# First projection with the weights stationary and three or four turned token tiles moving

**Profiler page.** How to read it: one execution, slowest core, us unless ns; L and a number is a source line. 1 busy time by engine, 2 the same in 40 slices (tenths; PEclk the granted TensorE clock), 3 DMA queues, 4 the chain that set the end, 5 groups by cost and what they waited for, 6 DMA issues and landing times. The chain is left out here.

```text
span 2550.3 us, 40834 instructions
## 1 busy us (share of the span) xinstructions
PE 2270.2 (89%) x15669; PEld 2084.0 (82%) x15669; DVE 1252.0 (49%) x1469; ACT 923.6 (36%) x1115; POOL 764.7 (30%) x881
## 2 busy tenths in 40 slices
PE   7997899999964699996099999999999999999980
PEld 5886587878753688885099999999999999999980
DVE  4332343425338356664645555555555555555543
ACT  3221445352623122221134444444444444444422
POOL 0000000000012667772354234444323344432003
PEclk9999899999975799998599999999999999999995
DMA  5554776777566345553346666676666666666637
GB/s 200 164 160 133 235 255 231 260 254 250 196 215 224 115 156 173 168 170 106 100 140 203 198 186 196 202 210 201 200 190 187 200 203 200 206 202 184 190 87 282
DMA packets 337379, 486.65 MB, mean 191 GB/s; under 512 B 24852, under 2 KB 261482, under 8 KB 335264
## 3 DMA queue, kind: packets, MB, share of 16 engines
q1 hardware_dynamic: 323104, 437.40, 52.4%
q0 software_dynamic: 10752, 35.79, 6.7%
q10 hardware_dynamic: 3456, 12.58, 1.3%
HBM read 385.44 MB, written 100.27 MB: 190 GB/s over the span
## 5 line engine op out<-in xcount | busy, mean ns | idle before, releaser
L1749 DVE TENSOR_TENSOR p_w_lo<-p_raw,p_w_hi 128x2048 fp32r<-128x2048 f32 x189 | 433.7, 2294 | 224.2 <-ACT p_w_hi L1707 224.2
L1707 ACT CAST p_w_hi<-p_raw 128x2048 fp32r<-128x2048 f32 x189 | 360.3, 1906 | 0.0
L71 PE MATMUL p_ps<-p_w_hi,p_t_hi 128*128 128x512 f32 x816 | 333.8, 409 | 29.1 <-DVE p_w_lo L669 18.9
L72 PE MATMUL p_ps<-p_w_lo,p_t_hi 128*128 128x512 f32 x816 | 325.2, 398 | 0.0
L73 PE MATMUL p_ps<-p_w_hi,p_t_lo 128*128 128x512 f32 x816 | 324.4, 398 | 0.0
L71 PE MATMUL p_G<-p_x_hi,p_w_hi 128*128 128x258 f32 x1024 | 292.0, 285 | 1.4 <-DVE p_x_lo L1753 1.4
L1929 POOL TENSOR_SCALAR p_hot<-lane,q_t 86x96 bf16<-86x96 f32 x366 | 292.5, 815 | 0.0
L71 PE MATMUL p_U<-p_x_hi,p_w_hi 128*128 128x258 f32 x1024 | 291.3, 284 | 0.0
L73 PE MATMUL p_G<-p_x_hi,p_w_lo 128*128 128x258 f32 x1024 | 289.8, 283 | 0.0
L72 PE MATMUL p_G<-p_x_lo,p_w_hi 128*128 128x258 f32 x1024 | 289.3, 283 | 0.0
L73 PE MATMUL p_U<-p_x_hi,p_w_lo 128*128 128x258 f32 x1024 | 288.8, 282 | 0.0
(11 more groups left out here) (285 smaller groups left out, 4658.7 us busy)
## 6 DMA issues: line engine op xcount, KB each, us to landing
p_raw<-in_w_gate SPq DMA_DIRECT2D x64, 1024.0 KB, 5.2
p_raw<-in_w_up SPq DMA_DIRECT2D x64, 1024.0 KB, 5.2
p_raw<-in_w_down SPq DMA_DIRECT2D x64, 1024.0 KB, 6.5
p_t_hi<-s_ht SPq DMA_DIRECT2D x68, 512.0 KB, 3.6
p_t_lo<-s_ht SPq DMA_DIRECT2D x68, 512.0 KB, 4.9
s_zq<-p_zs SPq DMA_DIRECT2D x68, 256.0 KB, 5.0
s_ht<-p_t_hi SPq DMA_DIRECT2D x17, 512.0 KB, 6.1
s_ht<-p_t_lo SPq DMA_DIRECT2D x17, 512.0 KB, 6.3
```

The source lines that it names most:

```text
L71: pe.matmul(out, a_hi, b_hi, start=start, stop=False)
L72: pe.matmul(out, a_hi, b_lo, start=False, stop=False)
L1707: act.copy(w_hi[i % 3][:], raw[:, i % 4]).then_inc(s["w_hi"], 1)
L1749: dve.tensor_tensor(w_lo[i % 3][:], raw[:, i % 4], f(w_hi[i % 3][:]), ALU.subtract).then_inc(s["w_lo"], 1)
```

**Starting point.**

| what | value |
|---|---|
| time, median of 3 | 2551.04 us (2546.78 to 2554.22) |
| the profiled execution's own time | 2552.13 us |
| its span | 2550.3 us |
| TensorE busy, whole span | 2270.2 us, 89% |
| VectorE, ScalarE, GpSimd busy | 49%, 36%, 30% |
| 120 to 160 us (first stage): TensorE busy, granted clock | 40.00 of 40 us, 1.00 |
| the same stretch: VectorE, ScalarE busy, share of the DMA engines | 13.68 us, 10.07 us, 0.52 |
| last busy instruction of the first stage; first transfer of the second issued | 244.1 us; 248.31 us |

**Task.**

```python
hs = jnp.concatenate([meta, x], axis=1)          # 16 + 2048 tokens of 1024
h = _rmsnorm(hs, norm1_g[l])
z = jnp.einsum('btd,dc->btc', h, w_in)
lru_x, lru_gate = z[..., :512], z[..., 512:1024] # the columns of the first stage
u = _centred_depthwise_conv(xb, conv_w, conv_b)  # along the tokens
y = (h_fwd + h_bwd) * jax.nn.gelu(gate)
```

**Modification.** The weights become the stationary operand and the turned tokens the moving one, in five runs of 3, 4, 4, 3 and 3 tiles. The first run leaves the 112 rows of padding out, so the products have 272, 512, 512, 384 and 384 columns. One product group gives 128 channels by the tokens of a run, which is `zl`'s layout, and it is stored from there; `turn_back` is gone. The turned tiles stand in two buffers of one run each. Three tiles are turned before the first product; run 0 works on six groups at once while the weights are split, in eight banks less two. The loops are written out. GpSimd's two scalar steps of the norm become one. The second stage reads `zl` without the padding, which it fills with zeros itself.

```diff
+    RUNS = [(0, 3), (3, 7), (7, 11), (11, 14), (14, 17)]
+    CT = 2 * LT
+    LEAD = 6
+    def width(r):
+        return (RUNS[r][1] - RUNS[r][0]) * P - (PAD if r == 0 else 0)
+    def turned_at(r, ct):
+        if r == 0:
+            return {0: [3], 1: [4], 6: [5], 7: [6]}.get(ct, [])
+        a, b = RUNS[r + 1] if r + 1 < len(RUNS) else (0, 0)
+        return [a + ct // 2] if ct % 2 == 0 and a + ct // 2 < b else []
...
-        t_hi, t_lo = ([mem.sb(f"p1_t_{x}{b}", [P, KC, P], F32R) for b in range(2)] for x in ("hi", "lo"))
-        zs = [mem.sb(f"p1_zs{b}", [P, D]) for b in range(2)]
-        zt = mem.sb("p1_zt", [P, 2, KC, P])
+        t_hi, t_lo = ([mem.sb(f"p1_t_{x}{b}", [P, KC, 4 * P], F32R) for b in range(2)] for x in ("hi", "lo"))
+        zt = [mem.sb(f"p1_zt{b}", [P, HALF]) for b in range(4)]
...
+                def store_z(r, ct):
+                    e = CT * r + ct
+                    taken(sp, e)
+                    first = RUNS[r][0] * P + (PAD if r == 0 else 0)
+                    sp.dma_start(dr["zl"][ct, :, first:first + width(r)], zt[e % 4][:, 0:width(r)]).then_inc(z_st[e % 4], 16)
...
                 for k in range(KC):
                     wait(act, w_ld[k % 4], 16 * (k // 4 + 1))
                     act.copy(w_hi[:, k, :], raw[:, k % 4, :]).then_inc(w_hi_ok, 1)
-                    if k in (3, 5):
-                        high(0, (k - 3) // 2)
-                squares(0, 2)
-                take(0, 0)
+                    if k < 3:
+                        high(k)
+                    if k in (1, 3, 5):
+                        squares(2 + k // 2)
...
                 for k in range(KC):
+                    if k < 3:
+                        low(k)
                     wait(dve, w_hi_ok, k + 1)
                     dve.tensor_tensor(w_lo[:, k, :], raw[:, k % 4, :], f(w_hi[:, k, :]), ALU.subtract).then_inc(w_lo_ok, 1)
-                    if k in (3, 5):
-                        low(0, (k - 3) // 2)
+                    if k in (1, 3, 5):
+                        normed(2 + k // 2)
...
+                def project(r, ct, k):
+                    start = PAD if r == 0 else 0
+                    cols, e = slice(start, start + width(r)), CT * r + ct
+                    return three(pe, ps[2 + e % 6][:, 0:width(r)], w_hi[:, k, ct * P:(ct + 1) * P], w_lo[:, k, ct * P:(ct + 1) * P],
+                                 t_hi[r % 2][:, k, cols], t_lo[r % 2][:, k, cols], k == 0, k == KC - 1)
+                for t in range(3):
+                    turn(t)
+                wait(pe, hi, 6)
+                wait(pe, lo, 6)
                 for k in range(KC):
                     wait(pe, w_lo_ok, k + 1)
+                    for ct in range(LEAD):
+                        last = project(0, ct, k)
+                        if k == KC - 1:
+                            last.then_inc(mm, 1)
+                    for t in turned_at(0, (k - 3) // 2) if k in (3, 5) else ():
+                        turn(t)
+                def slot(r, ct):
+                    e = CT * r + ct
+                    for t in turned_at(r, ct):
+                        if r or ct >= LEAD:
+                            turn(t)
+                    if e < LEAD:
+                        return
+                    if ct == 0:
+                        wait(pe, hi, 2 * RUNS[r][1])
+                        wait(pe, lo, 2 * RUNS[r][1])
+                    taken(pe, e - 6)
+                    for k in range(KC):
+                        last = project(r, ct, k)
+                    last.then_inc(mm, 1)
```

More of the change, by code:

```diff
@@ L90, in project_first, with run_of, place @@
 def project_first(nc, sem, io, dr, ident):
+    RUNS = [(0, 3), (3, 7), (7, 11), (11, 14), (14, 17)]
+    CT = 2 * LT
+    LEAD = 6
+    def run_of(t):
+        return next(r for r, (a, b) in enumerate(RUNS) if a <= t < b)
+    def place(t):
+        return (t - RUNS[run_of(t)][0]) * P
+    def width(r):
[5 more added lines that the diff above has]
+        return [a + ct // 2] if ct % 2 == 0 and a + ct // 2 < b else []
     with ExitStack() as ctx:
@@ L98, in project_first, with slots, taken, room @@
         g1 = mem.sb("p1_g1", [P, D])
-        xt, ht = mem.sb("p1_x", [P, 2, D]), [mem.sb(f"p1_h{b}", [P, D]) for b in range(2)]
+        xt, ht = [mem.sb(f"p1_x{b}", [P, D]) for b in range(3)], [mem.sb(f"p1_h{b}", [P, D]) for b in range(2)]
         junk = mem.sb("p1_junk", [P, D])
-        ssq, mean, rstd = (mem.sb(f"p1_{x}", [P, 2]) for x in ("ssq", "mean", "rstd"))
-        neg_half, inv_d, eps = (mem.sb(f"p1_{x}", [P, 1]) for x in ("neg_half", "inv_d", "eps"))
-        t_hi, t_lo = ([mem.sb(f"p1_t_{x}{b}", [P, KC, P], F32R) for b in range(2)] for x in ("hi", "lo"))
-        zs = [mem.sb(f"p1_zs{b}", [P, D]) for b in range(2)]
-        zt = mem.sb("p1_zt", [P, 2, KC, P])
+        ssq, mean, rstd = (mem.sb(f"p1_{x}", [P, NT]) for x in ("ssq", "mean", "rstd"))
+        neg_half = mem.sb("p1_neg_half", [P, NT])
+        t_hi, t_lo = ([mem.sb(f"p1_t_{x}{b}", [P, KC, 4 * P], F32R) for b in range(2)] for x in ("hi", "lo"))
+        zt = [mem.sb(f"p1_zt{b}", [P, HALF]) for b in range(4)]
         ps = mem.banks("p1_ps")
         w_ld = [sem(f"p1_w_ld{i}") for i in range(4)]
-        g_ld, x_ld = sem("p1_g_ld"), [sem(f"p1_x_ld{b}") for b in range(2)]
+        g_ld, x_ld = sem("p1_g_ld"), [sem(f"p1_x_ld{b}") for b in range(3)]
         w_hi_ok, w_lo_ok, cst, zero = (sem(f"p1_{x}") for x in ("w_hi_ok", "w_lo_ok", "cst", "zero"))
-        sq, mn, me, rs, h1, hn = (sem(f"p1_{x}") for x in ("sq", "mn", "me", "rs", "h1", "hn"))
+        sq, mn, rs, h1, hn = (sem(f"p1_{x}") for x in ("sq", "mn", "rs", "h1", "hn"))
         tr, hi, lo, mm, ev_a, ev_v = (sem(f"p1_{x}") for x in ("tr", "hi", "lo", "mm", "ev_a", "ev_v"))
-        ztr, zt_a, zt_v = (sem(f"p1_{x}") for x in ("ztr", "zt_a", "zt_v"))
-        ht_st, z_st = ([sem(f"p1_{x}{b}") for b in range(2)] for x in ("ht_st", "z_st"))
+        ht_st, z_st = [sem(f"p1_ht_st{b}") for b in range(2)], [sem(f"p1_z_st{b}") for b in range(4)]
+        def slots(eng, slot):
+            for r in range(len(RUNS)):
+                for ct in range(CT):
+                    slot(r, ct)
+        def taken(eng, e):
+            wait(eng, ev_v if e % 2 else ev_a, e // 2 + 1)
+        def room(eng, t):
+            r = run_of(t)
+            if r >= 2:
+                wait(eng, mm, CT * (r - 1))
+                wait(eng, ht_st[r % 2], 32 * sum(run_of(u) % 2 == r % 2 for u in range(RUNS[r - 1][0])))
         with nc.Block() as block:
@@ L119, in _, with load_x, store @@
             def _(sp):
[L120 to L138, removed]
+                def load_x(t):
+                    wait(sp, hn, t - 2)
+                    sp.dma_start(xt[t % 3][:], io["x"][(t - 1) * P:t * P, :]).then_inc(x_ld[t % 3], 16)
+                def store(t):
+                    b, cols = run_of(t) % 2, slice(place(t), place(t) + P)
+                    wait(sp, hi, 2 * t + 2)
+                    sp.dma_start(dr["ht"][t, 0].rearrange("p (k t) -> p k t", k=KC), f(t_hi[b][:, :, cols])).then_inc(ht_st[b], 16)
+                    wait(sp, lo, 2 * t + 2)
+                    sp.dma_start(dr["ht"][t, 1].rearrange("p (k t) -> p k t", k=KC), f(t_lo[b][:, :, cols])).then_inc(ht_st[b], 16)
+                def store_z(r, ct):
[3 more added lines that the diff above has]
+                    sp.dma_start(dr["zl"][ct, :, first:first + width(r)], zt[e % 4][:, 0:width(r)]).then_inc(z_st[e % 4], 16)
                 sp.dma_start(g1[:], io["norm1_g"].partition_broadcast(P)).then_inc(g_ld, 16)
                 wait(sp, zero, 1)
-                sp.dma_start(xt[PAD:P, 0, :], io["meta_tokens"]).then_inc(x_ld[0], 16)
-                load_x(0, 1)
+                sp.dma_start(xt[0][PAD:P, :], io["meta_tokens"]).then_inc(x_ld[0], 16)
+                load_x(1)
+                load_x(2)
                 for k in range(KC):
@@ L146, in _ @@
                     sp.dma_start(raw[:, k % 4, :], io["w_in"][k * P:(k + 1) * P, 0:D]).then_inc(w_ld[k % 4], 16)
[L147 to L162, removed]
+                    if k in (3, 5, 7):
+                        load_x(3 + (k - 3) // 2)
+                for t in range(3):
+                    store(t)
+                def slot(r, ct):
+                    for t in turned_at(r, ct):
+                        if t + 3 < NT:
+                            load_x(t + 3)
+                        if t - 1 >= 3:
+                            store(t - 1)
+                    if CT * r + ct:
+                        store_z(*divmod(CT * r + ct - 1, CT))
+                slots(sp, slot)
+                store(NT - 1)
+                store_z(len(RUNS) - 1, CT - 1)
                 for b in range(2):
-                    wait(sp, ht_st[b], 32 * ((NT + 1 - b) // 2))
-                    wait(sp, z_st[b], 16 * ((NT + 1 - b) // 2))
+                    wait(sp, ht_st[b], 32 * sum(run_of(t) % 2 == b for t in range(NT)))
+                for b in range(4):
```

(183 more changed lines are left out.)

**Predicted.** The prediction took TensorE to bound the first stage; savings of 15.3 + 9.2 + 1.9 us less 4.9 us for the start and slow level gave 21.5 us less, so 2529.5 us, range 2520 to 2539.

**After the run.** Faster: a run takes 0.66% less time than it did.

The changed kernel takes 2535.38 us (median of four, 2530.36 to 2536.92) against 2552.28 us (median of four, 2546.78 to 2554.22) for the kernel before: a ratio of 0.9934 with a 95% interval of 0.9913 to 0.9955, or 16.9 us less. The profiled execution of the changed kernel has a span of 2528.5 us and is the shortest of its four, so the stages are compared by their own landmarks before the whole is.

A forecast was written before the change was run, and what follows sets the result against it.

The forecast's parts named there:

- What bounds the stage: First stage: TensorE bounds it, one token tile taking 12.89 us without a gap.
- The transposes: First stage, TensorE: dropping the second group of eight per tile saves 17 times 0.90, 15.3 us.
- The products: First stage, TensorE: 960 new ones take 179.3 us against 188.5 us for 816 old ones, 9.2 us less.
- The later start: First product waits for a third tile: near 27 us, 5.3 us later, 4.4 us net of a turning moved ahead.
- Shorter products at the slow level: Start of the first stage, TensorE at its low clock level: perhaps 0.5 us more.
- Evictions and stores stay hidden: First stage: copying results out and storing them add no time.
- The tail: End of first stage, last product copied out, turned back, copied again and stored: loses about 1.9 us.
- The sum: Whole kernel: 15.3 + 9.2 + 1.9 - 4.9 = 21.5 us less, the second stage moving forward whole.

**Why the prediction was right, and which of its terms were off.**

**Main cause.** The kernel is faster because TensorE, which the first stage keeps busy without a gap, no longer turns each result back. With only those transposes left out of the old order, and the same stores, the kernel took 2533.77 us against 2551.43 (ratio 0.9924), and its second stage began 18.4 us earlier. The whole change gave a ratio of 0.9934 and a second stage 19.1 us earlier. Everything else in it, the padding left out, the new shape of the products, the later start, the stalls and the shorter tail, comes to 0.7 us in sum.

**What bounds the stage: right.** The prediction said that TensorE's own time sets the first stage. In the old trace a tile took 12.9 us on TensorE without idle time; without the second transposes it took 11.86 us. An engine's time on such a path shows in full.

**The transposes: too small, and one group counted twice.** The prediction split the 1.81 us between the last product of one tile and the first of the next in half, 0.90 us for each group of eight, 15.3 us for seventeen groups. Leaving the second group out measured 1.04 us a tile, 17.0 us at the last copy out of PSUM and 17.26 us from first product to last copy, though only sixteen of the groups lie ahead of that copy; the group that stays costs 0.87 us (12.03 us for a tile less two groups of products of 5.58). So the two groups are not alike, and the distance between two starts hid part of the cost: the first product after a group of transposes stands 0.31 us before the next one instead of 0.23. At the end, with no tile left to turn in between, TensorE also waited 0.83 us for a copy before it could turn the result back, once ahead of the last copy and once behind it. The seventeenth group lies behind the last copy, inside the 1.9 us that the prediction gave the tail, so its 0.90 us stood in the sum twice.

**The products: too large.** The sum said 9.2 us less for 960 shorter products instead of 816 long ones. From first product to last copy the kernel before takes 219.64 us and the changed one 198.84, 20.80 less; of this 17.26 are the second transposes (the run without them took 202.38), 0.9 is a turning moved ahead of the start, and 3.0 were lost in stalls. 20.80 - 17.26 - 0.9 + 3.0 leaves 5.6 us for the products. The prices measured in the rows give the same: 384 x 0.2325 + 384 x 0.176 + 192 x 0.127 is 181 us, and 816 x 0.229 is 187. About half of the error is the old product's price, 0.231 instead of 0.229, because the prediction counted the 0.31 us behind the transposes as a product's: 816 times that difference is 1.6 us. The rest is the new ones', each 0.0015 to 0.003 us dearer than forecast (0.231, 0.174 and 0.124). Leaving out the padding's columns is worth 9.1 us by itself, by the run that put them back; the other 3.5 us of it went into the new shape, in which 512 columns take 0.2325 us against 0.229. Why they do is not tested.

**The later start: right.** Forecast 5.3 us, measured 5.46 (first product at 27.35 instead of 21.89 us), with the third tile's turning at 23.34 us, 1.97 us long, on the path.

**Shorter products at the slow level, 0.5 us more: wrong, but small.** In the kernel before, the first ten products of 512 columns take 4.26 us, from 21.89 to 26.15 us, where ten cost 2.29 at 0.229: 1.97 us lost. In the changed one the first sixteen of 272 columns take 3.76 us, from 27.35 to 31.11, where they cost 2.03 at 0.127: 1.73 us lost. That is 0.2 us less, not 0.5 more. The low level is read from the distances here; the profile's clock reads 1.00 in both stretches.

**"Evictions and stores stay hidden": wrong.** TensorE waited 2.36 and 0.62 us in the first run of tiles, which the prediction had put at nothing. Two things met there. Finished results leave in bursts of six while only four tiles hold them for the store, and ScalarE does its copies and high parts in order, so a copy that waits for a store holds up the next tile. And the stores of tiles 0 to 2, put off until the weights are loaded, fill the queue, and token tiles arrive late. With eight tiles for the results instead of four the waits fell to 1.16 us and the last copy came 1.8 us earlier; the late token tile as the cause of the rest is read from rows (ScalarE idle for 2.67 us before the squares of tile 6), not tested. Busy share by stretch in the changed kernel (stretch, its length, busy us of TensorE, its weight loads, VectorE, ScalarE and GpSimd, then granted clock, DMA share, GB/s):

```profile
37.00:60.00 23.00, 20.33 (x163) 19.86 (x162) 13.59 (x19) 9.22 (x18) 2.21 (x6) 1.00 0.95 282
60.00:80.00 20.00, 19.68 (x93) 16.21 (x94) 9.54 (x13) 6.12 (x13) 2.21 (x6) 1.00 0.96 295
80.00:120.00 40.00, 40.00 (x186) 32.76 (x185) 11.61 (x15) 8.12 (x15) 2.21 (x6) 1.00 0.62 185
```

The DMA engines are 0.95 busy while the burst lasts and 0.62 after. It is the bytes, not the pieces: 295 GB/s at a share of 0.96 and 185 at 0.62 are both about 300 GB/s for a full share, as the 162 GB/s at 0.52 of the kernel before are (312), although the turned tiles now leave in pieces of 512 bytes. The Trainium skill, "DMA: Bandwidth & Descriptors", section Specifications, has 512 bytes as the least size for line rate; the trace agrees.

**The tail: too small.** Forecast 1.9 us, measured 3.8: from last copy to the second stage's first load 6.78 us before, 3.02 after. The copy, the turning back and the second copy account for 2.1 of it (2.69 us to the store's issue before, 0.59 after). The other 1.7 us lie between the last store's issue and the load (4.09 us before, 2.43 after), and the prediction had put nothing there: the last store moves 192 KB instead of 512. With the transposes left out and the store of 512 KB kept, this distance stayed 4.1 us.

**The sum.** Forecast 21.5 us less; the second stage begins 19.1 us earlier. The errors are +2.0 for the transposes, +1.9 for the tail and +0.5 for the slow level, and -3.6 for the products, -3.0 for the stalls and -0.2 for the start; they partly cancelled. That was luck: without the 4.4 us of errors in its favour the kernel would have come to about 2540 us, just outside the range.

**From 19.1 to the measured 16.9 us.** The stages behind are the same program up to the unused columns, but take 2302.0 us in the kernel before, 2299.3 in the changed one, 2305.6 with the second transposes left out of the old order, 2296.9 with the padding multiplied and 2298.6 with eight store tiles, one profiled execution each. This spread is larger than the difference between 19.1 and 16.9, whose own interval is 11 to 22 us, so no cause is sought for it. One part of the spread can be seen. ScalarE's one gate activation in each round of the second stage, in the kernel before and in the changed one:

```profile
343.44 2.03 ACT L637 ACTIVATE p_gate<-p_gate 128x2176 f32<-128x2176 f32 x1
460.06 2.03 ACT L637 ACTIVATE p_gate<-p_gate 128x2176 f32<-128x2176 f32 x1
```

```profile
324.12 1.93 ACT L630 ACTIVATE p_gate<-p_gate 128x2064 f32<-128x2064 f32 x1
439.20 1.93 ACT L630 ACTIVATE p_gate<-p_gate 128x2064 f32<-128x2064 f32 x1
554.20 1.93 ACT L630 ACTIVATE p_gate<-p_gate 128x2064 f32<-128x2064 f32 x1
670.80 1.93 ACT L630 ACTIVATE p_gate<-p_gate 128x2064 f32<-128x2064 f32 x1
```

A round takes 116.6 us before, and 115.1, 115.0 and 116.6 us in this execution of the changed kernel. The same two lengths occur in the other executions: 116.6 three times with the transposes left out, 115.1, 115.0, 116.6 with the padding, 116.6 three times with eight store tiles. So the changed second stage does not by itself bring short rounds, as with eight store tiles it had none. Whether the old one ever has them is not shown: neither of its two profiled executions did, though its seven other executions range from 2549.08 us at a mean granted clock of 0.936 to 2555.58 at 0.934. The two short rounds are 3.2 us of the changed kernel's profiled execution, which is 5.0 us below the median of its four.

**What to carry to other kernels.**

If a projection's result is wanted with its channels on partitions, make the weights stationary and the tokens moving, and no transpose of the result is needed; where TensorE has no gaps, the saving is the transposes' whole time, here 1.04 us for each group of eight. Price such a group by taking it out, or by the period of the loop, not by halving the distance between two instructions. Longer groups of tiles ask for a later start and for rings as long as the burst of results; both belong in the sum.

**What the runs showed of the hardware that was not expected.**

Rounds of the second stage last 116.6 or 115.0 us, with the same program of that stage and also within one execution. Busy share by stretch (columns as in the table of stretches above), around the boundary of the first two rounds in the kernel before:

```profile
378.00:380.00 2.00, 2.00 (x6) 1.58 (x5) 0.00 (x0) 0.00 (x0) 0.00 (x0) 0.50 1.06 378
...
384.00:386.00 2.00, 0.73 (x4) 0.26 (x2) 0.10 (x1) 1.24 (x3) 0.00 (x0) 1.00 0.17 37
386.00:388.00 2.00, 1.36 (x6) 1.09 (x6) 2.00 (x4) 2.00 (x5) 0.00 (x0) 0.94 0.97 330
388.00:390.00 2.00, 2.00 (x6) 1.61 (x5) 2.00 (x4) 1.50 (x3) 0.00 (x0) 0.50 1.02 338
390.00:392.00 2.00, 2.00 (x7) 1.55 (x7) 1.69 (x4) 0.00 (x0) 0.00 (x0) 0.70 0.98 412
```

And in the changed kernel, at the same boundary and (last row) after the next:

```profile
360.00:362.00 2.00, 2.00 (x7) 1.51 (x6) 0.00 (x0) 0.00 (x0) 0.00 (x0) 0.50 1.07 449
...
364.00:366.00 2.00, 1.43 (x7) 0.85 (x5) 0.00 (x0) 0.53 (x2) 0.00 (x0) 1.00 0.00 0
366.00:368.00 2.00, 0.65 (x3) 0.53 (x4) 1.40 (x3) 2.00 (x5) 0.00 (x0) 1.00 0.75 260
368.00:370.00 2.00, 2.00 (x10) 1.64 (x9) 2.00 (x4) 2.00 (x5) 0.00 (x0) 1.00 1.00 321
370.00:372.00 2.00, 2.00 (x10) 1.67 (x9) 1.69 (x5) 0.21 (x1) 0.00 (x0) 1.00 1.05 405
...
482.00:484.00 2.00, 2.00 (x6) 1.53 (x5) 2.00 (x4) 1.62 (x4) 0.00 (x0) 0.50 0.95 329
```

In both TensorE idles for 1.9 us while it waits for new weights. In the kernel before the granted clock falls to 0.50, the 1.2 GHz level, about 1 us after that idle time (6 products in 2 us instead of 10); in the changed one it stays at 1.00 there, and falls instead after the next boundary. The clock is also low ahead of the idle time, for some 3.5 us (at 378 us before, at 360 us in the changed kernel), while TensorE is busy. Added up over stretches of 2 us, each of the eleven rounds of 116.6 us holds 6.8 to 6.9 us at the low level and each of the four of 115.0 or 115.1 holds 3.4, an estimate from the clock column; half of the difference is 1.7 us, and the measured difference of the rounds is 1.5 to 1.6. What decides how long the clock stays low in a round is not explained by any run here. Two of the three rounds were short in two of the five profiled executions, and none in the other three.
